# A transformer block's prologue: modulation units in another order, the first two projection units interleaved

### What does this kernel compute?

```python
c_act = jax.nn.silu(c)
mod = c_act @ mod_w[l] + mod_b[l]                       # 1024 -> 6 * 1024
sh_m, sc_m, g_m, sh_f, sc_f, g_f = jnp.split(mod, 6)
h = rms_norm(x, norm_g[l, 0]) * (1.0 + sc_m) + sh_m
u = h @ w1 + b1                                         # 1024 -> 2048, conformer_conv
a, gt = jnp.split(u, 2, axis=-1)
u = a * jax.nn.sigmoid(gt)
u = causal_dwconv(u, dw, dwb)                           # 31 taps
...
```

### What does the change do?

Modulation units are loaded as shift 0, scale 0, shift 1, scale 1 and so on. The reciprocal of the root is taken ahead of unit 5 and X is multiplied by it there, two chunks at a time; the gain and the shift of a chunk are applied by ScalarE, once into OH (rounded) and once into Y, and VectorE subtracts the two. Weight tiles 0 and 1 are loaded behind modulation units 5 and 9; their residues are made ahead of units 9 and 12. TensorE runs units 0 and 1 together, chunk by chunk, with four constant products behind each chunk but the last; ahead of them it forms 10 constant products instead of 14, on another signal.

```diff
--- before.py
+++ after.py
@@ -421,7 +421,8 @@
                     sp.wait_ge(S("xstat_done"), 3)
                 if isinstance(m, int) and m == LAST_MODS:
                     sp.wait_ge(mm_done, START["att_out"])
-                sp.dma_start(mod_at(m, s), wmod[ds(m, 1)].rearrange("a p n -> p (a n)")).then_inc(mod_landed[s], 16)
+                given = m // 2 + DC * (m % 2) if isinstance(m, int) and m < MOD_START else m
+                sp.dma_start(mod_at(m, s), wmod[ds(given, 1)].rearrange("a p n -> p (a n)")).then_inc(mod_landed[s], 16)
 
             def load_unit(name, i, r):
                 kt = TILES[name]
@@ -464,8 +465,8 @@
                     sp.dma_start(con_sb[:, 0:EARLY], con[:, 0:EARLY]).then_inc(con_landed, 16)
                 if m == 1:
                     sp.dma_start(par_sb[:], par).then_inc(par_landed, 16)
-            for r in range(LEAD):
-                load_unit("conv_up", 0, r)
+                if m in (5, 9):
+                    load_unit("conv_up", 0, (m - 5) // 4)
 
             def body(name, i):
 
@@ -527,8 +528,27 @@
                 kt, start = TILES[name], START[name]
                 down = kt == KT_DOWN
 
+                def two_units():
+
+                    for r in range(2):
+                        pe.wait_ge(lo_made, r + 1)
+                    for k in range(KT):
+                        pe.wait_ge(operand_ready, k + 1)
+                        w = slice(k * P, (k + 1) * P)
+                        for r in range(2):
+                            pe.matmul(PS[r][:, 0:T], lo[:, r, w], oh[:, k], start=(k == 0), stop=False)
+                            pe.matmul(PS[r][:, 0:T], hi[:, r, w], ol[:, k], start=False, stop=False)
+                            ins = pe.matmul(PS[r][:, 0:T], hi[:, r, w], oh[:, k], start=False, stop=(k == KT - 1))
+                            if k == KT - 1:
+                                ins.then_inc(mm_done, 1)
+                        if k < KT - 1:
+                            keep_busy(4, 7)
+
                 def body(i, last):
-                    for r in range(SLOTS):
+                    both = start == 0 and isinstance(i, int) and i == 0
+                    if both:
+                        two_units()
+                    for r in range(2 if both else 0, SLOTS):
                         u = start + 4 * i + r
                         k0 = kt * (r % 2) if down else 0
                         bank = PS[r - r % 2 if down else r]
@@ -594,8 +614,8 @@
 
             pe.wait_ge(con_landed, 16)
             norm(0)
-            pe.wait_ge(mod_done, 11)
-            keep_busy(14, 7)
+            pe.wait_ge(S("xn_made"), 2)
+            keep_busy(10, 7)
             layer("conv_up", OH, OL, between_conv_units)
             keep_busy(5, 6)
             early_taps(DC - 1, 1)
@@ -1147,7 +1167,12 @@
             for s in range(LEAD):
                 act.wait_ge(raw_landed[s], 16)
                 act.activation(hi[:, s, 0:KT * P], raw[:, s, 0:KT * P], ACT.Copy).then_inc(hi_made, 1)
-            norm(0, [(OH, 0, 0)])
+            for c in range(DC):
+                act.wait_ge(S("ht_ready"), c + 1)
+                act.activation(OH[:, c], HT[:, c], ACT.Identity, scale=ngain[:, 0, c:c + 1], bias=mods[:, c:c + 1]
+                               ).then_inc(S("oh_ready"), 1)
+                act.activation(Y[:, c], HT[:, c], ACT.Identity, scale=ngain[:, 0, c:c + 1], bias=mods[:, c:c + 1]
+                               ).then_inc(S("oh_ready"), 1)
 
             def conv_up(i, r, u):
                 if r % 2:
@@ -1545,37 +1570,51 @@
                     chain.link(dve.tensor_tensor(bgain[:], rgain[:, 0], cols("cm_b2", 0, DC), ALU.mult))
                 dve.sem_inc(S("gate_ready"), 1)
 
-            dve.wait_ge(S("cond_ready"), 1)
-            for m in range(MOD_START):
-                if m == 4:
-                    dve.memset(upad[:, :, 0:PAD], 0.0).then_inc(S("upad_zero"), 1)
-                if m == 9:
-                    dve.wait_ge(par_landed, 16)
-                    chain.link(dve.tensor_tensor(small[:, 2:3], col("lam", 0), col("lam", 1), ALU.mult))
-                    chain.link(dve.tensor_tensor(small[:, 3:4], col("lam", 2), col("lam", 3), ALU.mult))
-                    invert(inv[:, 1], root[:, 1], S("xroot_ready"), 1)
-                mod_unit(m, m % SLOTS, m // SLOTS + 1)
-            modulation(0, 16, 16)
-            scale_gain(0, 0)
-
             def first_lo(s):
 
                 dve.wait_ge(hi_made, s + 1)
                 dve.tensor_tensor(lo[:, s, 0:KT * P], raw[:, s, 0:KT * P], hi[:, s, 0:KT * P].bitcast(F32), ALU.subtract
                                   ).then_inc(lo_made, 1)
 
-            def first_norm(c):
-                stt(out=HT[:, c], in0=X[:, c], scalar=ngain[:, 0, c:c + 1], in1=inv[:, 1], op0=ALU.mult, op1=ALU.mult
-                    ).then_inc(S("ht_ready"), 1)
-            for c in range(4):
-                first_norm(c)
-            first_lo(0)
-            for c in range(DC):
-                low_part(HT, OH, OL, c, 0)
-                if c + 4 < DC:
-                    first_norm(c + 4)
-                if c == 2:
+            def first_modulation(c):
+                dve.wait_ge(mod_done, 2 * c + 2)
+                chain.link(dve.tensor_tensor(mods[:, c:c + DC + 1:DC], mod_sums[:, 2 * c:2 * c + 2],
+                                             par_sb[:, COL["mod_b"] + c:COL["mod_b"] + c + DC + 1:DC], ALU.add))
+                stt(out=ngain[:, 0, c:c + 1], in0=mods[:, DC + c:DC + c + 1], scalar=1.0, in1=col("norm_g", c),
+                    op0=ALU.add, op1=ALU.mult).then_inc(S("ht_ready"), 1)
+
+            def first_operand(c):
+                oh_count[0] += 2
+                dve.wait_ge(S("oh_ready"), oh_count[0])
+                dve.tensor_tensor(OL[:, c], Y[:, c], OH[:, c].bitcast(F32), ALU.subtract).then_inc(operand_ready, 1)
+
+            dve.wait_ge(S("cond_ready"), 1)
+            for m in range(MOD_START):
+                if m == 3:
+                    dve.memset(upad[:, :, 0:PAD], 0.0).then_inc(S("upad_zero"), 1)
+                if m == 5:
+                    invert(inv[:, 1], root[:, 1], S("xroot_ready"), 1)
+                    for p in range(4):
+                        two = slice(2 * p, 2 * p + 2)
+                        dve.tensor_tensor(HT[:, two], X[:, two], inv[:, 1].unsqueeze(1).to_broadcast([P, 2, T]), ALU.mult
+                                          ).then_inc(S("xn_made"), 1)
+                    dve.wait_ge(S("xn_made"), 4)
+                    dve.wait_ge(par_landed, 16)
+                    first_modulation(0)
+                    first_modulation(1)
+                if m == 9:
+                    first_lo(0)
+                if m == 12:
                     first_lo(1)
+                mod_unit(m, m % SLOTS, m // SLOTS + 1)
+                if m >= 5 and m % 2:
+                    first_modulation(m // 2)
+                    first_operand(m // 2 - 2)
+            first_operand(DC - 2)
+            first_operand(DC - 1)
+            chain.link(dve.tensor_tensor(small[:, 2:3], col("lam", 0), col("lam", 1), ALU.mult))
+            chain.link(dve.tensor_tensor(small[:, 3:4], col("lam", 2), col("lam", 3), ALU.mult))
+
             def conv_up(i, r, u):
 
                 if r % 2 == 0:
```

### What does the profiler show before the change?

The page is one execution under the profiler, slowest core; times in us unless marked ns, Lnnn a source line. Parts: engine busy times, 40 slices in busy tenths (PEclk is TensorE's granted clock), DMA queues, the critical chain, the costliest instruction groups (busy, mean ns, idle before and its releaser), DMA issues.

```text
span 1581.2 us, 31078 instructions
## 1 busy us (share of the span) xinstructions
PE 1493.3 (94%) x11554; PEld 1408.4 (89%) x11554; DVE 1117.6 (71%) x1726; ACT 754.8 (48%) x1280; POOL 224.8 (14%) x237
## 2 busy tenths in 40 slices
PE   3999999999999999999999888989999999999997
PEld 2998799999997789999888877779999998899997
DVE  6888889987896678873686775267775365677743
ACT  3553655553446655564266511244444455644452
POOL 0000213321000113330000100011331000133310
PEclk8899999999999999999999978799999999999999
DMA  8544436689683325565332300034566443356661
GB/s 332 180 180 152 173 127 220 239 323 352 237 299 117 112 88 187 186 212 187 133 107 80 108 1 1 8 118 129 186 184 215 143 160 107 107 172 186 193 209 63
DMA packets 68135, 257.59 MB, mean 163 GB/s; under 512 B 7512, under 2 KB 9696, under 8 KB 67680
## 3 DMA queue, kind: packets, MB, share of 16 engines
q1 hardware_dynamic: 68064, 256.64, 48.3%
HBM read 255.55 MB, written 1.06 MB: 162 GB/s over the span
## 4 chain that ended last, share of the span: by engine, by line
PE 79%; DVE 13%; ACT 3%; DMA 2%; issue 2%; SPq 0%; ACTq 0%; DVEq 0%
PE ps L546 21%; PE ps L548 21%; PE ps L547 21%; PE ps L515 4%; DVE inv L1457 2%; DVE lo L1426 1%; DMA modraw<-in_wmod 1%; DVE modraw L1432 1%; PE ps L507 1%; DVE Y L1465 1%; PE ps L574 1%; PE ps L651 1%; PE ps L797 1%; DVE X L1470 1%; PE ps L564 1%
## 5 line engine op out<-in xcount | busy, mean ns | idle before, releaser
L546 PE MATMUL ps<-OH,lo 128*128 128x256 f32 x2176 | 628.1, 289 | 23.2 <-DVE lo L1426 5.8
L1426 DVE TENSOR_TENSOR lo<-raw,hi 128x1024 fp32r<-128x1024 f32 (+1 forms) x350 | 474.1, 1371 | 207.3 <-ACT hi L1003 206.8
L547 PE MATMUL ps<-OL,hi 128*128 128x256 f32 x2176 | 615.4, 283 | 0.0
L548 PE MATMUL ps<-OH,hi 128*128 128x256 f32 x2176 | 614.9, 283 | 0.0
L546 PEld LDWEIGHTS ps<-OH,lo 128*128 128x128 f32 x2176 | 412.7, 190 | 38.2 <-issue 11.5
L547 PEld LDWEIGHTS ps<-OL,hi 128*128 128x128 f32 x2176 | 415.8, 191 | 0.9
L548 PEld LDWEIGHTS ps<-OH,hi 128*128 128x128 f32 x2176 | 412.8, 190 | 0.0
L1003 ACT ACTIVATE hi<-raw 128x1024 fp32r<-128x1024 f32 (+1 forms) x350 | 379.9, 1110 | 14.7 <-PE ps L548 12.2
L546 PE MATMUL ps<-GH,lo 128*128 128x256 f32 x704 | 197.5, 281 | 0.0
L547 PE MATMUL ps<-GL,hi 128*128 128x256 f32 x704 | 197.5, 281 | 0.0
L548 PE MATMUL ps<-GH,hi 128*128 128x256 f32 x704 | 197.5, 281 | 0.0
(11 more groups left out here) (324 smaller groups left out, 1745.8 us busy)
## 6 DMA issues: line engine op xcount, KB each, us to landing
raw<-in_w SPq DMA_DIRECT2D x288, 512.0 KB, 3.6
raw<-in_w SPq DMA_DIRECT2D x64, 704.0 KB, 5.2
modraw<-in_wmod SPq DMA_DIRECT2D x85, 512.0 KB, 5.2
modlate<-in_wmod SPq DMA_DIRECT2D x6, 512.0 KB, 5.0
modlast<-in_wmod SPq DMA_DIRECT2D x5, 512.0 KB, 5.3
l<-in_lora_in SPq DMA_DIRECT2D x1, 1536.0 KB, 6.6
l<-in_lora_out SPq DMA_DIRECT2D x1, 1536.0 KB, 10.0
X<-in_xin SPq DMA_DIRECT2D x1, 1024.0 KB, 6.5
```

The source lines that it names most:

```text
L546: pe.matmul(bank[:, 0:T], lo[:, r, w], oh[:, k0 + k], start=first, stop=False)
L547: pe.matmul(bank[:, 0:T], hi[:, r, w], ol[:, k0 + k], start=False, stop=False)
L548: ins = pe.matmul(bank[:, 0:T], hi[:, r, w], oh[:, k0 + k], start=False, stop=final)
L1426: dve.tensor_tensor(lo[:, s, 0:kt * P], raw[:, s, 0:kt * P], hi[:, s, 0:kt * P].bitcast(F32), ALU.subtract).then_inc(lo_made, 1)
```

### How fast was the old version?

| | before |
|---|---|
| median of 3 runs, us | 1582.42 (1580.14 to 1585.79) |
| profiled execution, us / its span, us | 1582.96 / 1581.2 |
| TensorE (PE) busy, us, share | 1493.3, 94% |
| VectorE (DVE) busy, us, share | 1117.6, 71% |
| ScalarE (ACT) busy, us, share | 754.8, 48% |
| mean granted TensorE clock, share of full | 0.968 |
| chain that ended last: PE / DVE / ACT / DMA | 79% / 13% / 3% / 2% |
| weight tile of 512 KB, from issue to landing, median us | 3.6 |
| modulation tile of 512 KB, from issue to landing, median us | 5.2 |

### Faster or slower?

New time over old: 1.0075, so slower.

| | before | after |
|---|---|---|
| median of 8 runs each, us | 1583.72 (1579.23 to 1592.74) | 1594.67 (1590.62 to 1601.3) |
| ratio of the times, 95% interval | | 1.0075, 1.0057 to 1.0093 |
| span of the profiled execution, us | 1581.2 | 1593.2 |
| first convolution products on TensorE, at us | 53.13 | 65.74 |
| TensorE busy, us | 1493.3 | 1501.1 |

The account below looks back on a forecast made before the run. TensorE was taken to bound the first projection: from about 42 us, 5.7 + 12.1 us of products and 2 us of half clock put unit 2 at about 62 us, 12 later, giving 1594 us, range 1585 to 1599.

Parts of the forecast that it names:

- TensorE bounds the first projection, so that a later start of unit 2, the next weight tile, is paid in full: First projection: TensorE busy 12.81 of 12.93 us of a pair's period; nothing behind unit 2 has slack to give back.
- Before the change, unit 2 starts at 49.93 us: End of units 0 and 1, kernel before: TensorE starts unit 2 at 49.93 us, convolution products follow at 53.13 us.
- VectorE's first operand waits for weight tile 1, to 30 us: Behind modulation unit 5, 23.4 us: tile 1 load, landing 3.6 us, conversion and two ScalarE passes, to 30 us.
- The second residue, which both units wait for, is there at about 42 us: Ahead of modulation unit 12: six more units, two residues and three groups of small passes, to about 42 us.
- The 28 constant products cost 12.1 us and none of it is hidden: Units 0 and 1 on TensorE: 28 at 0.43 us, 12.1 us, operands being ready before TensorE comes to them.
- The cold start costs 2 us: Start of units 0 and 1: TensorE, idle from about 26 to 42 us, starts at half clock, priced at 2 us.
- If the residues and ScalarE came early, the kernel would be faster than before, at 1579 us: Products keep step with modulation units; last operand near 44 us decides; unit 2 starts 3 us sooner; 1579 us; faster 0.12.

### Why was the prediction right, and what it had wrong?

The main cause of the measured outcome: in the middle of units 0 and 1, the first two weight tiles' products, TensorE carries out 28 products of constants that nobody reads. The operands behind them are already there, because TensorE starts these two units late, at 42.16 us, when the second residue (the low half of weight tile 1) is made. With the constant products alone taken out, the first convolution products came at 57.36 us instead of 65.74, 8.4 of the 12.6 us lost, and the kernel took 1587.86 us. With weight tile 1 alone loaded one place earlier, they came at 61.06 us, 4.7 us sooner, and it took 1590.9. With that tile and both residues early and the constant products left in, it was 54.25 us, 11.5 sooner, and 1585.52; with the products out as well, 52.30 us, 13.4 sooner, and 1584.31. So the late inputs and the products cost their time together: either repair alone takes back most of it, and the two amounts, 8.4 and 11.5 us, don't add up. In the kernel before the first convolution products come at 53.13 us, and it took 1584.59 us in the runs timed beside these.

Step by step:

- *TensorE bounds the first projection, so that a later start of unit 2, the next weight tile, is paid in full.* Right. The start moved by 12.6 us (50.29 to 62.91), the first convolution products by 12.6, the profiled span by 12.0, the median by 11.0 (ratio 1.0075, interval 1.0057 to 1.0093). A pair of units takes 12.93 us on either side of the change, 12.81 of them busy on TensorE before and 12.83 after.
- *Before the change, unit 2 starts at 49.93 us.* Misread by 0.4 us: the product at 49.93 us begins the last chunk of unit 1, and unit 2 starts at 50.29. The delay forecast was so 11.7 us and not 12.
- *VectorE's first operand waits for weight tile 1, to 30 us.* Right: the load goes out at 23.82 us, behind one that waits for modulation unit 5, and the operand starts at 30.33. The landing was put at 3.6 us, the median over the whole kernel, where 4.42 were measured, and rounding up made good for it. The order of ScalarE's program makes the link: the conversion of tile 1 stands ahead of the first scaled chunk, and the load of tile 1 stands behind one that waits for a slot which modulation unit 5 gives free. Moved ahead of that load, tile 1 took 4.4 us off VectorE's longest wait (6.5 to 2.1).
- *The second residue, which both units wait for, is there at about 42 us.* Right: TensorE starts at 42.16 us, after 15.4 us of standing still.
- *The 28 constant products cost 12.1 us and none of it is hidden.* Right for the path of this kernel: full-clock groups of four took 1.73 us each in the chain, and VectorE had its last operand ready at 49.35 us, 13.6 us before TensorE was through units 0 and 1. It is not what leaving them out gives back, which was 8.4 us: unit 2 then waited 2.1 us for its own residue and ran at half clock for most of its length, 1.8 us more.
- *The cold start costs 2 us.* Too small. Units 0 and 1 took 20.75 us, where 28 products of 0.43 and 48 of 0.12 us make 17.8: the half clock cost about 3 us, until 48.3 us. The first group of constant products took 3.41 us instead of 1.73. The estimate came from 14 constant products of the kernel before, which took 7.75 us instead of 6.0: by that excess, an estimate, they ran some 3.5 us at half clock, and units 0 and 1 ran at it for 6.1 us (42.16 to 48.31). The Trainium skill says in "TensorE: Matmul & The Clock Gate", "What's actually happening", that the throttled state is the default, and activity is what releases it; in this stretch the trace agrees, with the granted clock at 0.50 between 35 and 40 us, where TensorE does nothing, and 1.00 from 48.31 us on. For the first 10 us, in which TensorE does nothing either, the profile's row has 1.00, which does not bear the rule out.
- *If the residues and ScalarE came early, the kernel would be faster than before, at 1579 us.* This was the strongest way to the other side, and its price fell. With just that done the kernel took 1585.52 us, ratio 1.0016 (0.9994 to 1.0038). It left out that the last modulation tiles then come too late (VectorE waited 1.5 us for two of them, and one landed after 6.40 us), and that the operands of the last three chunks come together behind the last modulation unit, so that constant products between them are pure delay.

The predicted 1594 us lies 0.7 us off the measured 1594.67, which is closer than its steps were, and in part luck. It set 12 us on the 1582.42 us of three runs. Unit 2 came 12.6 us later, for the cold start was dearer by 1 us; the median rose by 11.0 us only, from 1583.72 us in eight runs.

What the change was built on gains little here. Applying scale and shift on ScalarE costs it two passes a chunk instead of one, and VectorE still has its modulation units to sum in the same stretch: with everything early and no constant products, the last operand is ready at 45.9 us and unit 2 starts at 49.21 us, against 50.29 before, and the medians show no gain (ratio 1.0, interval 0.9976 to 1.0024). Between that last operand and unit 2 lie a table load (1.28 us), a conversion and a residue, one behind the other: from there on the chain of waits no longer depends on how units 0 and 1 are cut. The Trainium skill gives a measured 1283 ns for such a load in "ScalarE: Activation LUTs", "What ACT_TABLE_LOAD costs"; the trace agrees. The same place adds about 1380 ns of drain for every switch to another set of tables; here ScalarE's next instruction starts 1.30 us after the load does (45.47 to 46.77 us), so that none shows.

### What carries over to other kernels?

Products that only keep the clock up are cheap in a gap and full price in a queue: put them where the engine waits for certain, and count what they cost if their wait is already over when they start. When two streams are joined (two units in one loop), the later of their inputs gates both, so look up in every engine's program order what stands in front of that later input, a load blocked behind a slot wait above all. And before paying for a faster clock, see whether the stretch is paced by another engine: with the inputs early, half clock between the chunks cost nothing.

### What was not expected of the hardware?

- With the inputs early and no constant products, TensorE was busy for 7.82 of the 15.2 us from 29.8 to 45 us, at a mean granted clock of 0.54, and yet it was back at full clock when unit 2 began at 49.21 us. Just before, it had worked from 44.72 to 48.6 us with no wait. With the inputs late and no constant products, it worked almost without a gap from 42.25 to 50.6 us, at full clock from 47 us on, stood still for 2.1 us, began unit 2 at full clock and fell to half inside it, from 53.8 us: 4.63 us for the unit instead of 2.83. What made the difference was not tested apart.
- A 512 KB tile took 4.42, 5.98 or 6.40 us to land. The DMA engines were busy for 0.68, 0.82 and 0.98 of those three stretches, so the slower landings fell into the fuller ones; that one causes the other was not tested. With residues and weight tiles moved forward, it was the last modulation tiles that VectorE waited for.
